# A two-block transformer kernel: row loads on ScalarE's queue, earlier roots, joint leading chunks, and norms of block 1 on columns

**Profile.** One profiled execution on the slowest core, in us unless ns is written; L12 is line 12 of the kernel. 1 busy time (PEld: TensorE's weight loads), 2 busy tenths in 40 slices (PEclk: granted clock), 3 DMA queues, 4 the chain that ended last, 5 costly groups with the idle time before them and its releaser, 6 DMA issues.

```text
span 3612.0 us, 47403 instructions
## 1 busy us (share of the span) xinstructions
PE 3480.2 (96%) x17252; PEld 2895.4 (80%) x17252; DVE 1835.5 (51%) x2744; ACT 1215.9 (34%) x1905; POOL 390.1 (11%) x430
## 2 busy tenths in 40 slices
PE   7989999999999999999999989999999999899998
PEld 4879788888867878888888778888888886778886
DVE  5756765544356443445444555434543456554343
ACT  3356131121235432233223355323232323643232
POOL 2012400000111210001000213000100011320001
PEclk8989999999999999999999999999999999999999
DMA  5410233333221023333333311333333333023332
GB/s 193 134 31 1 93 105 124 121 117 123 81 61 45 24 77 98 97 95 93 105 89 109 87 36 42 93 99 95 97 93 99 93 99 81 24 65 96 96 99 76
DMA packets 551253, 314.77 MB, mean 87 GB/s; under 512 B 31102, under 2 KB 524888, under 8 KB 551128
## 3 DMA queue, kind: packets, MB, share of 16 engines
q1 hardware_dynamic: 551128, 313.12, 29.1%
HBM read 310.98 MB, written 2.10 MB: 87 GB/s over the span
## 4 chain that ended last, share of the span: by engine, by line
PE 87%; DVE 6%; ACT 4%; issue 2%; POOL 1%; SPq 0%; DMA 0%; ACTq 0%; DVEq 0%; POOLq 0%
PE ps L769 25%; PE ps L771 25%; PE ps L770 25%; PE ps L1231 3%; PE ps L1207 1%; PE ps L830 1%; DVE nmax L2038 1%; PE ps L873 1%; DVE scr L1734 1%; ACT scr L1540 1%; DVE hl_lat L1726 1%; PE ps L1173 1%; ACT w_hi_sb L1266 1%; PE ps L1174 1%; DVE hl_ctx L1642 0%
## 5 line engine op out<-in xcount | busy, mean ns | idle before, releaser
L1583 DVE TENSOR_TENSOR w_lo_sb<-w_raw,w_hi_sb 128x1024 fp32r<-128x1024 f32 (+1 forms) x460 | 588.3, 1279 | 1273.4 <-ACT w_hi_sb L1266 1271.9
L1266 ACT ACTIVATE w_hi_sb<-w_raw 128x1024 fp32r<-128x1024 f32 (+1 forms) x460 | 506.2, 1101 | 1399.4 <-PE ps L771 1373.5
L769 PE MATMUL ps<-hh_lat,w_lo_sb 128*128 128x512 f32 x1872 | 747.6, 399 | 26.7 <-DVE hl_lat L1726 22.7
L770 PE MATMUL ps<-hl_lat,w_hi_sb 128*128 128x512 f32 x1872 | 731.3, 391 | 0.0
L771 PE MATMUL ps<-hh_lat,w_hi_sb 128*128 128x512 f32 x1872 | 730.8, 390 | 0.0
L769 PEld LDWEIGHTS ps<-hh_lat,w_lo_sb 128*128 128x128 f32 x1872 | 352.6, 188 | 120.5 <-DVE hl_lat L1726 22.9
L770 PEld LDWEIGHTS ps<-hl_lat,w_hi_sb 128*128 128x128 f32 x1872 | 353.0, 189 | 75.4 <-issue 5.8
L771 PEld LDWEIGHTS ps<-hh_lat,w_hi_sb 128*128 128x128 f32 x1872 | 352.7, 188 | 74.5
L769 PE MATMUL ps<-h2h,w_lo_sb 128*128 128x512 f32 x704 | 275.2, 391 | 1.9 <-DVE z L2009 1.5
L771 PE MATMUL ps<-h2h,w_hi_sb 128*128 128x512 f32 x704 | 273.9, 389 | 0.0
L770 PE MATMUL ps<-h2l,w_hi_sb 128*128 128x512 f32 x704 | 273.9, 389 | 0.0
(11 more groups left out here) (300 smaller groups left out, 5482.7 us busy)
## 6 DMA issues: line engine op xcount, KB each, us to landing
w_raw<-in_ffn_w_gu SPq DMA_DIRECT2D x176, 512.0 KB, 3.8
w_raw<-in_w_ff SPq DMA_DIRECT2D x128, 512.0 KB, 4.1
w_raw<-in_ffn_w_down SPq DMA_DIRECT2D x64, 704.0 KB, 4.6
z<-in_w_mod SPq DMA_DIRECT2D x64, 512.0 KB, 5.2
w_raw<-in_w_in SPq DMA_DIRECT2D x56, 512.0 KB, 3.8
w_raw<-in_w_out SPq DMA_DIRECT2D x32, 512.0 KB, 3.9
scr<-in_w_mod SPq DMA_DIRECT2D x16, 512.0 KB, 5.1
scr<-in_w_mod SPq DMA_DIRECT2D x3, 2048.0 KB, 12.3
```

The costliest lines, as they stand in the source:

```text
L769: nc.tensor.matmul(dst, wl, hi[:, k, 0:n], start=(k == 0), stop=False)
L770: nc.tensor.matmul(dst, wh, lo[:, k, 0:n], start=False, stop=False)
L1266: nc.scalar.activation(w_hi_sb[:, slot, 0:width], w_raw[:, slot, 0:width], ACT.Copy).then_inc(S["w_hi"], 1)
L1583: nc.vector.tensor_tensor(w_lo_sb[:, slot, 0:width], w_raw[:, slot, 0:width], w_hi_sb[:, slot, 0:width].bitcast(F32), ALU.subtract).then_i ...
```

**Timings so far.**

- median of three runs: 3614.43 us
- the profiled execution: 3613.76 us, span 3612.0 us
- TensorE matmuls busy: 3480.2 us (96%)
- VectorE busy: 1835.5 us (51%)
- ScalarE busy: 1215.9 us (34%)
- GpSimd busy: 390.1 us (11%)
- chain that ended last: TensorE 87%, VectorE 6%, ScalarE 4%
- granted TensorE clock from 51.4 to 64.3 us: 0.64
- granted TensorE clock from 1009 to 1026 us: 1.00

**Task.**

```python
# block 1, twice (x: 512 rows "lat", ctx: 256 rows, D = 1024)
m_lat = modulation(c, w_mod[l], b_mod[l])          # silu(c) @ w_mod + b_mod: shifts, scales, gates
h_lat = modulate(rmsnorm(x_lat, norm1_g[l]), sh1, sc1)      # first norm of the layer
z_lat = h_lat @ w_in[l]                                     # and the same for ctx
x_lat = x_lat + ga1 * (concat([attn_lat, gm_lat]) @ w_out[l])
x_lat = x_lat + ga2 * sqrelu_mlp(modulate(rmsnorm(x_lat, norm2_g[l]), sh2, sc2), w_ff1[l], w_ff2[l])
# rmsnorm: x * rsqrt(mean(x*x over D) + EPS) * g;  modulate: h * (1 + scale) + shift
# ctx does the same in layer 0; in layer 1 it only gives keys and values.
# block 2, twice: swiglu, a mixer of three kinds, swiglu; then a final norm
```

**Modification.**

- The small row loads and pool_k are issued by ScalarE in place of SyncE, and the fourth piece of w_mod has a home of its own (the room of ctx's h tiles), so it waits for nothing.
- In the setup, squares are made on ScalarE and added on VectorE for both lat and ctx; the averages are issued ahead of block 3, and roots, reciprocals and the first two weight splits come before the rows of block 3 are taken.
- The leading two chunks behind a norm are multiplied together for lat, tile by tile (product_pair).
- In the three later norms of block 1 ("compact") the eighth tile is squared on ScalarE and added on VectorE, ahead of the weight split there; sums stand in columns of 128 rows (six columns with ctx, four without), and the roots and reciprocals are taken of these. A product of a constant and a diagonal matrix spreads them over the partitions again, into PSUM. Fewer idle products are made.

```diff
@@ SyncE, setup @@
-   (pool_k, the row loads and b_mod: all 'put' calls)         # now the same calls in ScalarE's setup, act.dma_start
     for t in range(TT): sp.dma_start(z[:, t * D:(t + 1) * D], a["x"]...)
     mod_load(0)
...
     mod_load(2)
-    sp.wait_ge(S["mod_used"], 1)
     mod_load(3)
@@ TensorE @@
+def product_pair(dsts, kt, hi, lo, n, before):
+    for k in range(kt):
+        before(k)
+        for s in range(2):
+            wh = w_hi_sb[:, s, k * P:(k + 1) * P]
+            wl = w_lo_sb[:, s, k * P:(k + 1) * P]
+            nc.tensor.matmul(dsts[s], wl, hi[:, k, 0:n], start=(k == 0), stop=False)
+            nc.tensor.matmul(dsts[s], wh, lo[:, k, 0:n], start=False, stop=False)
+            mm = nc.tensor.matmul(dsts[s], wh, hi[:, k, 0:n], start=False, stop=(k == kt - 1))
...
     block(2)
+    pe.wait_ge(S["x_sum"], 2 * KD)
+    for s, b in (("lat", 0), ("ctx", 4)):
+        mm = nc.tensor.matmul(bank(b, W[s]), konst[:, K_AVG_D:K_AVG_D + P], sq_sum[s], start=True, stop=True)
+    mm.then_inc(S["sum_ready"], 1)
     block(3)
...
-    if st.to_h: idle_products(3 + 2 * len(st.sets))
-    norm_sum(st, up_banks)
-    if st.to_h: idle_products(7 + len(st.sets))
+    if not st.compact:
+        norm_sum(st, up_banks)
+        continue
+    tiles = [(s, t) for s in st.sets for t in range(W[s] // P)]
+    if not feeds(...the stage before...):
+        idle_products(3)
+    pe.wait_ge(S["sumsq"], st.at("sumsq", 0))
+    for i, (s, t) in enumerate(tiles):
+        mm = nc.tensor.matmul(bank(0)[:, i:i + 1], sq_sum[s][:, t * P:(t + 1) * P],
+                              konst[:, K_AVG_D:K_AVG_D + 1], start=True, stop=True)
+    mm.then_inc(S["sum_ready"], 1)
+    idle_products(1)
+    for i, (s, t) in enumerate(tiles):
+        pe.wait_ge(S["rs_diag"], st.at("rs_diag", i + 1))
+        mm = nc.tensor.matmul(rs_home(st, s)[:, t * P:(t + 1) * P], konst[:, K_AVG_D:K_AVG_D + P],
+                              rs_diag[s][:, t * P:(t + 1) * P], start=True, stop=True)
+        if t == W[s] // P - 1:
+            mm.then_inc(S["rs_cast"], 1)
+    idle_products(2)
@@ ScalarE @@
+    if st.compact:
+        n = sum(W[s] // P for s in st.sets)
+        root(rs_cols(st.sets), bank(0)[:, 0:n]).then_inc(S["root_ready"], 1)
...
+    if splits_sum(st):                                  # end of linear_r ahead of a compact norm
+        act.wait_ge(S["r_taken"], st.at("r_taken", KD))
+        for name in st.sets:
+            nc.scalar.activation(sq_late[name], X[name][:, KD - 1, :], ACT.Square).then_inc(S["sq_last"], 1)
@@ VectorE @@
     (first norm)  for g in range(2): split(g, g, KD)
+                  dve.wait_ge(S["mod_used"], 4)
+                  nc.vector.tensor_copy(mod_rows[:, 3 * MB:4 * MB], bank(5)[0:2, :]).then_inc(S["mod_taken"], 1)
+    if st.compact:
+        dve.wait_ge(S["root_ready"], st.at("root_ready", 1))
+        nc.vector.reciprocal(rs_cols(st.sets), rs_cols(st.sets)).then_inc(S["rs_col"], 1)
+        dve.wait_ge(S["rs_col"], st.at("rs_col", 1))
+        for i, (s, t) in enumerate([(s, t) for s in st.sets for t in range(W[s] // P)]):
+            nc.vector.tensor_scalar(rs_diag[s][:, t * P:(t + 1) * P], ident, rs_col[:, i:i + 1], float(D),
+                                    ALU.mult, ALU.mult).then_inc(S["rs_diag"], 1)
...
     (linear_r)
-    split(c + (st.chunk0 + 2 + s), s, nkt)
+    if not ends:                                        # ends: the last chunk ahead of a compact norm
+        split(c + (st.chunk0 + 2 + s), s, nkt)
     dve.wait_ge(S["chunk_done"], c + (st.chunk0 + s + 1))
     x += gate * product                                 # as before
+    if ends:
+        dve.wait_ge(S["sq_part"], st.at("sq_part", 1))  # GpSimd's sum of the first seven tiles
+        for i, name in enumerate(st.sets):
+            dve.wait_ge(S["sq_last"], st.at("sq_last", i + 1))
+            o = nc.vector.tensor_tensor(sq_sum[name], sq_sum[name], sq_late[name], ALU.add)
+        o.then_inc(S["sumsq"], 1)
+        split(c + (st.chunk0 + 2 + s), s, nkt)
```

More of the change, by code:

```diff
@@ L167, in build_program @@
         zero_col = place("zero_col", [P, 1])
+        rs_col = place("rs_col", [P, 6])
         one_col = place("one_col", [P, 1])
@@ L183, in zt, with x_square @@
             return z[:, 14 * T + i * C:14 * T + (i + 1) * C]
+        def x_square(n):
+            return z[:, 1536 + 512 * (n % 4):2048 + 512 * (n % 4)]
         X = {"lat": x_lat, "ctx": x_ctx}
@@ L203, in build_program @@
         w_loaded = [S["w_loaded0"], S["w_loaded1"]]
-        mod_loaded = [S[f"mod_loaded{i}"] for i in range(3)]
+        mod_loaded = [S[f"mod_loaded{i}"] for i in range(4)]
         fd_loaded = [S[f"fd_loaded{i}"] for i in range(3)]
@@ L232, in add_norm @@
         def add_norm(sets, a_col, b_col, to_h=True, block2=False):
-            Stage("norm", dict(sum_ready=1, root_ready=1, rstd_ready=1, norm_t=KD * len(sets), h_hi=KD * len(sets),
-                               h_lo=KD * len(sets)), sets=sets, a_col=a_col, b_col=b_col, to_h=to_h, block2=block2)
+            compact = to_h and any(s.chunks for s in stages)
+            n = 1 if compact else len(sets)
+            counts = dict(rs_col=1, rs_diag=sum(W[s] // P for s in sets), rs_cast=len(sets)) if compact else dict(rstd_ready=n)
+            Stage("norm", dict(counts, sum_ready=1, root_ready=n, norm_t=KD * len(sets), h_hi=KD * len(sets),
+                               h_lo=KD * len(sets)), sets=sets, a_col=a_col, b_col=b_col, to_h=to_h, block2=block2, compact=compact)
         def col(r):
@@ L240, in no_shift @@
             return zero_col[:, 0:1]
-        Stage("setup", dict(sumsq=2))
+        Stage("setup", {})
         Stage("mod", {})
@@ L272, in build_program @@
                       gm=[(s2, g) for s2 in more for g in range(4)] if s == "lat" else [])
-            Stage("linear_r", dict(r_taken=8, sumsq=1), 8, src="w_out", l=l, sets=more, gate=gate(0), group=None,
+            Stage("linear_r", dict(r_taken=8, sumsq=1, sq_part=1, sq_last=len(more)), 8, src="w_out", l=l, sets=more, gate=gate(0), group=None,
                   final=True, kt=KD, prep=None, block2=False)
@@ L279, in build_program @@
                 ends = last and l == L - 1
-                Stage("linear_r", dict(r_taken=8, sumsq=1 * last, norm_t=8 * ends, h_hi=8 * ends, h_lo=8 * ends), 8,
+                split_sq = len(more) * (last and not ends)
+                Stage("linear_r", dict(r_taken=8, sumsq=1 * last, norm_t=8 * ends, h_hi=8 * ends, h_lo=8 * ends,
+                                       sq_part=int(split_sq > 0), sq_last=split_sq), 8,
                       src="w_ff2", l=l, sets=more, gate=gate(1), group=g, final=last, kt=KD,
@@ L395, in mod_slot @@
         def mod_slot(n):
-            at0 = scr[:, 2048 + n * 4096:6144 + n * 4096] if n < 2 else z[:, 6656:10752]
+            at0 = scr[:, 2048 + n * 4096:6144 + n * 4096] if n < 2 else (z[:, 6656:10752], ctx_scr[:, :])[n - 2]
             return at0.rearrange("p (k m) -> p k m", k=KD)
@@ L474, in build_program @@
         norm_rs = {"lat": scr[:, 0:512], "ctx": scr[:, 512:768]}
+        rs_diag = {"lat": scr[:, 0:512], "ctx": scr[:, 512:768]}
+        sq_late = {"lat": z[:, 1536:2048], "ctx": z[:, 3584:3840]}
         norm_tmp = [scr[:, 768 + 512 * i:1280 + 512 * i] for i in range(2)]
@@ L484, in build_program, with splits_sum, rs_cols, rs_home @@
         ff_r = {"lat": [z[:, 3584:4096], z[:, 4096:4608]], "ctx": [z[:, 4608:4864], z[:, 4864:5120]]}
+        def splits_sum(st):
+            return st.final and not st.block2
+        def rs_cols(sets):
+            return rs_col[:, 0:sum(W[s] // P for s in sets)]
+        def rs_home(st, s):
+            if not st.compact:
+                return norm_rs[s]
+            return bank({"lat": 2, "ctx": 6}[s], W[s])
         def n_keys(st, qt):
@@ L632, in _ @@
                         sp.dma_start(konst[:], a["consts"][:, 0:8 * P]).then_inc(S["konst_loaded"], 16)
[L633 to L659, removed]
                         w0 = a["w_mod"][0].rearrange("(k p) m -> p k m", p=P)
                         def mod_load(n):
-                            sp.dma_start(mod_slot(n % 3), w0[:, :, n * MB:(n + 1) * MB]).then_inc(mod_loaded[n % 3], 16)
+                            sp.dma_start(mod_slot(n), w0[:, :, n * MB:(n + 1) * MB]).then_inc(mod_loaded[n], 16)
                         for t in range(TT):
@@ L780, in norm_sum @@
                     mm.then_inc(S["sum_ready"], 1)
+                def product_pair(dsts, kt, hi, lo, n, before):
[7 more added lines that the diff above has]
+                            mm = nc.tensor.matmul(dsts[s], wh, hi[:, k, 0:n], start=False, stop=(k == kt - 1))
+                            if k == kt - 1 and s == 0:
+                                first = mm
+                    return first, mm
                 def run_linear(st, free, banks, xs, splits=None, inputs=None, sums=False):
@@ L797, in first_pair @@
                         total = kt_of(st) * (len(sets) if inputs == "h_lo" else 1)
```

(129 more changed lines are left out.)

6 lines of the change are left out of this document (3 added, 3 removed).

**Forecast.** TensorE was taken to bound the kernel, with gains where it waits: setup and block 1's four norms. The terms summed to 40.5 us, 3574 us; with 3 us taken back, 3577 us, 8 in 10 between 3563 and 3592.

**Outcome.** The edit saved 1.0% of the run time.

The changed kernel takes 3578.49 us (median of four runs, 3575.85 to 3581.76), the one before 3614.52 us (four runs). The ratio is 0.9899, with a 95% interval of 0.9882 to 0.9916: 36.0 us less. The profiled execution of after spans 3580.0 us, 32.0 less than that of before.

The account below looks back on a forecast made before the run.

Parts of the forecast that it names:

- 3 taken back for the clock: Whole kernel: 3 us of the gain taken back, since fewer idle products may let the granted clock fall.
- one term of the setup: Setup: x starts sooner with the small row loads on ScalarE's queue, counted as 4 us.
- The norms: Block 1's three later norms: earlier split and sum, six columns inverted; 12 us, 8 us, and 5.5 us with lat alone.
- The second part: Setup: averages, roots and reciprocals nearly hidden beside the fourth modulation block; 5 us of the 10.26 us wait.
- I count 4 us: Setup: x leaves about 6.5 us sooner but shares transfer engines with the rows, so 4 us gained.
- The joint leading chunks: Behind the norms: second chunk fills TensorE's gaps; about 1 us at each of three ctx places, 3 us lat alone.
- The way to slower: At each norm the clock stays low for some 90 products, and row loads starve: 3625 us; slower given 0.02.

**Why the prediction was right in its sum, and where its steps missed.**

The main cause of the outcome is the three later norms of block 1. With these alone put back as they were, the kernel took 3600.19 us in place of 3578.49: 21.7 of the 36.0 us. Within them the earlier sum of squares weighs most (alone undone it gave back 15.4 us), then the columns (8.6 us). The forecast was 37.5 us less, 40.5 by its terms with 3 taken back for the clock, and 36.0 were measured. Not every term held, and that the total came so near is in part luck: the 2.5 us that one term of the setup lacks are about what was taken back for another reason.

- The norms were forecast at 12 us (layer 0's second), 8 and 5.5 (layer 1's first and second). They gave 9.5, 8.4 and 5.3 in the profiled execution, from the end of the last product to the next first one. The 2.5 us missing at layer 0's second norm are a low clock in that execution. The timeline of the changed kernel there:

```profile
410.07 4.88 PE L853 MATMUL ps<-one_col,z 128*128 128x1 f32 x32
...
412.18 1.03 DVE L2074 TENSOR_TENSOR z<-z 128x512 f32<-128x512 f32 x2 [0.77 <-ACT z L1576]
...
414.82 2.70 PE L931 MATMUL ps<-konst,z 128*128 128x1 f32 x12
...
419.22 2.77 PE L937 MATMUL ps<-scr,konst 128*128 128x128 f32 x12
421.18 1.41 DVE L1844 SCALAR_TENSOR_TENSOR scr<-x_lat,gains,ps 128x512 f32<-128x512 f32 x2 [1.76 <-PE ps L937]
```

  The sixteen column sums for the modulation run first and take 4.88 us. Behind them averages and diagonals take 2.70 and 2.77 us; in layer 1's first norm the same instructions take 1.50 and 1.60. With the leading chunks multiplied one after the other again, which leaves this code as it is, the same instructions went like this:

```profile
410.00 3.63 PE L853 MATMUL ps<-one_col,z 128*128 128x1 f32 x32
...
413.50 1.48 PE L931 MATMUL ps<-konst,z 128*128 128x1 f32 x12
...
416.09 2.79 PE L937 MATMUL ps<-scr,konst 128*128 128x128 f32 x12
```

  There the stretch took 10.5 us, 12.5 less than before the change, and so it did with half of x turned ahead of the small rows. In these two executions the 12 us were right. The 3 us that the prediction took back because fewer idle products might let the clock fall are the size of what the first execution lost here. That the idle products were the reason is not shown: the column sums stand ahead of every idle product of this norm and were slow already, and in the kernel before, with all its idle products, they took 4.91 us.
- The setup was forecast at 9 us: 4 by x starting sooner, 5 by averages and reciprocals beside block 3. The first product came 5.9 us sooner in the profiled execution, 6.5 to 7.7 in four others with the same setup. The second part held: from the first turn of x to the first product it was 48.55 us before and 44.19 after, 4.4 less, and 5.1 to 6.2 less in the four others. The step that failed is "I count 4 us": the first turn of x came 1.5 us sooner (1.4 to 1.7 in the others). The prediction saw that rows and x would share the transfer engines, but took x for what TensorE would wait for. It was the rows: b_mod, issued at about the same time as before, was turned at 13.79 us in place of 9.71. With half of x's transposes put ahead of the rows' they began at 10.51 us, so x was in place 3.7 us before it was used. Even then the first product came at 57.74 us, no sooner than in the others, as ScalarE takes the turned tiles only behind the rows.

  The Trainium skill, on the page "DMA: Bandwidth & Descriptors", section "Queues, rings and completion order", says that each transfer engine takes turns between the queues that it has work for, a packet at a time. The traces fit that, without showing the turns themselves: on their own queue the rows weren't held until the 2 MB of w_mod issued before them on the other queue, at 3.20 us, had landed 12.7 us later, but the last took 5.4 us from the end of its issue (8.43) to its use, where before, with little else under way, it took under 1.8.
- The joint leading chunks were forecast at 1 us for each place with ctx and 3 us with lat alone, 6 together. The two profiled executions show 1.6 us each and 0.6, 5.5 together: a sum nearly right from sizes that were not. With lat alone TensorE waited 1.89 us for the weights of the next chunk, which come only once both chunks end, and in this execution the clock fell behind that wait. The timeline of the changed kernel there:

```profile
1269.99 1.23 DVE L1676 TENSOR_TENSOR w_lo_sb<-w_raw,w_hi_sb 128x1024 fp32r<-128x1024 f32 x1 [2.72 <-ACT w_hi_sb L1311]
...
1271.35 0.49 PE L766 MATMUL ps<-hh_lat,w_lo_sb 128*128 128x512 f32 x1 [1.89 <-DVE w_lo_sb L1676]
...
1273.23 0.63 PE L766 MATMUL ps<-hh_lat,w_lo_sb 128*128 128x512 f32 x1
...
1274.51 0.63 PE L766 MATMUL ps<-hh_lat,w_lo_sb 128*128 128x512 f32 x1
...
1275.79 0.39 PE L766 MATMUL ps<-hh_lat,w_lo_sb 128*128 128x512 f32 x1
```

  Eight products start about 0.43 us apart in place of 0.23, which takes back 1.6 us. The same wait of 1.89 us stands in four other traces with joint chunks. In one of them the clock was low behind it too. In three it was not, chunk 5's weights came 19.4 us after the first product, and the gain with lat alone was 2.1 us in place of 0.6. So the 3 us were too many by about 1 us, and the rest is the clock of this execution. In whole runs the joint chunks can't be told from nothing: without them the kernel took 3580.40 us, 1.9 more, with intervals that overlap.
- The way to slower, the clock falling at each norm and staying low for some 90 products, didn't come. The clock fell in places, such as the eight products above, and at layer 1's first norm it stayed at 1.00 in the profiled execution (980 to 1015 us). The row loads did come late behind the big ones, by about 4 us, which ate most of what x's sooner start was to give.

**What to carry to other kernels.**

A short serial chain between two long products is worth taking apart link by link: here the order of two instructions (the update ahead of a weight split) and the engine that adds the last tile gave, undone together, more than the cheaper reciprocals (15.4 and 8.6 us). When a load is moved to a queue of its own, ask what the first consumer waits for afterwards; it may be the moved load. A wait on TensorE can cost twice: behind one of 4.78 us the next averages took 2.72 us in place of 1.50. And before a shortfall in one trace is put down to the code, the same stretch should be read in a second execution: here 3.0 us of it came and went with the clock.

**What the runs showed of the hardware.**

- TensorE's clock fell without an idle TensorE. From 410 to 424 us of the changed kernel it was busy for all 14.00 us, with sixteen column sums and six averages of one column each at the start, and the granted clock was 0.63, between its two levels of 1.2 and 2.4 GHz.
- The same instructions ran at either level in different executions. Over the column sums at layer 0's second norm the granted clock was 0.72 in the changed kernel (410.07 to 414.82 us) and in the kernel before (418.07 to 422.85), and 1.00 in the kernel with half of x turned first (407.87 to 411.36), where it fell to 0.68 only later (414.0 to 418.3). In the kernel before, the idle products behind the column sums started at the lower level (x14 in 8.31 us, where x14 take 6.17 at the full clock), and the averages waited for them.
- Behind a wait of 1.89 us the products ran at the lower level in two traces of five.
- A load of 48 KB on a queue of its own was used 5.4 us after its issue beside loads of 2 MB, and under 1.8 us after it with little else under way.
- Identical parts of the program differed by steps of 1.6 us from one execution to the next, each a short spell of a lower granted clock (0.95 to 0.97 over 40 to 60 us). Such spells and the 3.0 us at layer 0's second norm are as large as the spread of some 6 us between runs of one kernel here. Parts below that are better read from the stretch in several traces than from totals or from one trace.
